# Twelve projection blocks of a hybrid encoder layer: from a two-part split with three products to TensorE's float32 form

## The edit

The twelve own-frame blocks are no longer split. Nine of them land whole in places of the ring of split pairs, the three late gates stay in the staging slots (15 blocks are still split), and TensorE multiplies all twelve in float32 with the raw own frames times the gain. For that GpSimd writes the gained own frames over the raw ones, and the raw ones are loaded a second time, later, for the residual sum. The results need no sum of two halves any more. The remaining splits are dealt out anew: GpSimd now makes the low parts of the values block and of retention blocks from the fifth on, and VectorE the rest. The first three output blocks wait for the last gate, since the gates stay in the staging slots. The diff, cut to its core:

```diff
@@ -56,35 +56,41 @@
+SPLIT = [IK, AV, AK, *range(R_KV, RG_REST)]
+STAGED = [*SPLIT, *range(RG_REST, OUT)]
+PAIR = {IK: 4, AV: 5, AK: 6, **{b: (b - R_KV) % RING for b in range(R_KV, RG_REST)}}
+WHOLE = {IQ: 0, IQ + 1: RING, IQ + 2: 1, IQ + 3: RING + 1, AQ: 4, AQ + 1: RING + 4, AQ + 2: 5, AQ + 3: RING + 5,
+         RG_FIRST: 7}
+
+
 def raw_slot(b):
-    return b % RAW_EARLY if b < OUT else (b - OUT) % RAW
+    if b in WHOLE:
+        return RAW_EARLY + WHOLE[b]
+    return STAGED.index(b) % RAW_EARLY if b < OUT else (b - OUT) % RAW
-    which = lambda i: i % RAW_EARLY if i < OUT else i % LANDINGS
-    return which(b), sum(which(i) == which(b) for i in range(b)) + 1
+    return b % LANDINGS, b // LANDINGS + 1
-    return b in (1, 3, 5, 7, 9) if b < 10 else True
+    return b == AV or b >= R_KV + 4
-    return sum(by_pool(i) == by_pool(b) for i in range(b))
+    return sum(by_pool(i) == by_pool(b) for i in SPLIT[:SPLIT.index(b)])
-    plan = {("ik", 0): [6, 7], ("iq", 0): [8], ("iq", 1): [9], ("iq", 2): [10], ("iq", 3): [11], ("ix", 2): [12],
-            ("ix", 6): [13], ("ix", 10): [14], ("ak", 0): [15], ("aq", 0): [16], ("aq", 1): [17], ("aq", 3): [18],
-            ("kv", 3): [19]}
+    plan = {("ik", 0): [AK], ("iq", 2): [R_KV], ("iq", 3): [R_KV + 1], ("ix", 2): [R_KV + 2], ("ix", 6): [R_KV + 3]}
     for m in range(PAIRS):
-        plan["kv", TILES + 2 * m + 1] = [20 + m]
-        plan["rq", m // 2] = [24, 25] if m < 2 else [26]
+        plan["kv", 2 * m + 1] = [R_KV + 4 + m]
+        plan["kv", TILES + 2 * m + 1] = [RQ + m]
     return plan
@@ -251,6 +257,7 @@
     sq_m, t_m = place_in(region, "sq_mix", [P, DC, MINE]), place_in(region, "t_mix", [P, DC, MINE])
+    x_again = place_in(region, "x_again", [P, DC, MINE])
     sq_h = t_m[:, 0]
@@ -386,15 +392,24 @@
+        def x_with_gain(k):
+            return x_gain[:, k % 2, :, 0:rows_of(k)] if k < OWN else x_raw(k)
+
+        def place_free(eng, b):
+            if R_KV <= b < R_KV + 2:
+                eng.wait_ge(q_done, PAIRS)
+            elif R_KV + 4 <= b < R_KV + 8:
+                eng.wait_ge(*((q_done, 2 * PAIRS), (q_done, 2 * PAIRS), (k_done, 6), (g_done, 1))[b - R_KV - 4])
+            elif RQ <= b < RG_REST:
+                eng.wait_ge(kv_done, TILES)
+            elif AQ <= b < AQ + 2:
+                eng.wait_ge(k_done, 3)
+            elif AQ + 2 <= b < RG_FIRST:
+                eng.wait_ge(v_done, TILES)
+
         def last_use(b):
-            if b < R_KV:
-                return ([(k_done, 3), (v_done, TILES)] + [(q_done, m + 1) for m in range(PAIRS)] + [(k_done, 6)]
-                        + [(q_done, PAIRS + m + 1) for m in range(PAIRS)] + [(g_done, 1)])[b]
-            if b < RG_REST:
-                return ((kv_done, TILES), (kv_done, KV_UNITS), (rq_done, 2))[(b - R_KV) // 4]
-            first, done = ((RG_REST - 1, g_done) if b < OUT else (OUT, m_done) if b < UP else (UP, u_done) if b < DOWN else
-                           (DOWN, d_done))
+            first, done = (OUT, m_done) if b < UP else (UP, u_done) if b < DOWN else (DOWN, d_done)
             return done, b - first + 1
@@ -413,13 +428,12 @@
             raw_landed(act, b)
-            if b >= RING:
-                act.wait_ge(*last_use(b - RING))
-            nc.scalar.activation(w[0][:, b % RING], raw(b), ACT.Copy).then_inc(w_hi, 1)
+            place_free(act, b)
+            nc.scalar.activation(w[0][:, PAIR[b]], raw(b), ACT.Copy).then_inc(w_hi, 1)
         def split_lo(eng, kind, b):
-            eng.wait_ge(w_hi, b + 1)
-            kind.tensor_tensor(w[1][:, b % RING], raw(b), w[0][:, b % RING].bitcast(F32),
+            eng.wait_ge(w_hi, SPLIT.index(b) + 1)
+            kind.tensor_tensor(w[1][:, PAIR[b]], raw(b), w[0][:, PAIR[b]].bitcast(F32),
                                ALU.subtract).then_inc(w_lo[by_pool(b)], 1)
@@ -434,9 +448,12 @@
                 which, times = landing(b)
-                if RAW_EARLY <= b < OUT + RAW_EARLY:
-                    wait_low(sp, b - RAW_EARLY)
-                elif b == OUT + RAW_EARLY:
+                if b in WHOLE:
+                    place_free(sp, b)
+                elif b < OUT:
+                    if STAGED.index(b) >= RAW_EARLY:
+                        wait_low(sp, STAGED[STAGED.index(b) - RAW_EARLY])
+                elif b == OUT:
@@ -531,8 +548,6 @@
                     act.dma_start(toep_d[:, :, 0:TOEP], repeated(toep[:], 1, NEW)).then_inc(toep_out, 16)
-            for b in (2, 3):
-                split_hi(act, b)
@@ -543,9 +558,6 @@
                 nc.scalar.activation(av[0:n, t], av_place(t)[0:n, 0:P], ACT.Copy, scale=rs_col[0:n, t:t + 1]).then_inc(v_part, 1)
-            for b in (4, 5):
-                split_hi(act, b)
-
             def split(slot):
@@ -588,8 +600,8 @@
             for m in range(PAIRS):
-                act.wait_ge(q_raw, m + 1)
-                nc.scalar.activation(qT[0][:, m], aqf[:, m, 0:P], ACT.Copy).then_inc(q_hi, 1)
+                act.wait_ge(q_done, m + 1)
+                nc.scalar.activation(qT[0][:, m], bank[iq_bank[m]][:, 0:P], ACT.Copy).then_inc(q_hi, 1)
                 split(("iq", m))
@@ -604,7 +616,7 @@
             for m in range(PAIRS):
-                act.wait_ge(q_raw, PAIRS + 2 * m + 2)
+                act.wait_ge(q_raw, m + 1)
                 nc.scalar.activation(qT[0][:, m], aqf[:, m, 0:P], ACT.Copy).then_inc(q_hi, 1)
@@ -644,7 +656,8 @@
                 nc.scalar.activation(sq_r[:, i], bank[2 + i][:, 0:2 * MINE], ACT.Square).then_inc(o_sq, 1)
-
+            act.dma_start(x_again[:, :, 0:P], a["x_p"][OWN]).then_inc(x_last[0], 16)
+            act.dma_start(x_again[:, :, P:MINE], a["x_s"]).then_inc(x_last[1], 16)
@@ -701,10 +714,12 @@
                 x_arrived(pool, k)
-                if k >= 2:
+                if k >= OWN:
+                    pool.wait_ge(x_squared, k + 1)
+                elif k >= 2:
                     pool.wait_ge(x_hi, k - 1)
                     pool.wait_ge(x_lo, k - 1)
-                nc.gpsimd.tensor_tensor(x_gain[:, k % 2, :, 0:n], x_raw(k), repeated(gains[:, 0], 2, n),
+                nc.gpsimd.tensor_tensor(x_with_gain(k), x_raw(k), repeated(gains[:, 0], 2, n),
                                         ALU.mult).then_inc(x_gained, 1)
@@ -716,16 +731,11 @@
                 power(cells, cells).then_inc(scaled, 1)
-            for b in range(2, 6):
-                if by_pool(b):
-                    split_lo(pool, nc.gpsimd, b)
-            split(*[("ik", g) for g in range(2)], *[("iq", m) for m in range(PAIRS)], *[("ix", j) for j in range(16)], ("ak", 0),
-                  *[("aq", m) for m in range(PAIRS)])
             pool.wait_ge(const_in, CONST)
@@ -948,17 +957,14 @@
             keys("ik", 0, (bank[5], bank[6], bank[7][:, P:MINE]), kiS)
-            def queries_low(m, n, new):
+            def queries_low(m, n, src, new):
                 dve.wait_ge(q_hi, n + 1)
-                nc.vector.tensor_tensor(qT[1][:, m], aqf[:, m, 0:P], qT[0][:, m].bitcast(F32), ALU.subtract).then_inc(q_lo, 1)
-                nc.vector.tensor_copy(new[:, NEW * m:NEW * (m + 1)], aqf[:, m, P:MINE]).then_inc(q_new, 1)
-
-
-            dve.wait_ge(toep_out, 16)
+                nc.vector.tensor_tensor(qT[1][:, m], src[:, 0:P], qT[0][:, m].bitcast(F32), ALU.subtract).then_inc(q_lo, 1)
+                nc.vector.tensor_copy(new[:, NEW * m:NEW * (m + 1)], src[:, P:MINE]).then_inc(q_new, 1)
+
+
             for m in range(PAIRS):
-                dve.wait_ge(q_done, m + 1)
-                nc.vector.reduce_sum(aqf[:, m], halves(bank[iq_bank[m]]), axis=AXIS_X).then_inc(q_raw, 1)
-                queries_low(m, m, iqS)
+                queries_low(m, m, bank[iq_bank[m]], iqS)
                 split(("iq", m))
@@ -988,20 +995,17 @@
+            dve.wait_ge(toep_out, 16)
             for m in range(PAIRS):
                 dve.wait_ge(q_done, PAIRS + m + 1)
-                nc.vector.reduce_sum(aqf[:, m], halves(bank[aq_bank[m]]), axis=AXIS_X).then_inc(q_raw, 1)
-                dve.wait_ge(q_raw, PAIRS + 2 * m + 1)
-                nc.vector.scalar_tensor_tensor(aqf[:, m], aqf[:, m], -1.0, rs[:, mine], ALU.mult, ALU.mult).then_inc(q_raw, 1)
-                queries_low(m, PAIRS + m, aqS)
-                split(("aq", m))
+                nc.vector.scalar_tensor_tensor(aqf[:, m], bank[aq_bank[m]][:, 0:MINE], -1.0, rs[:, mine], ALU.mult,
+                                               ALU.mult).then_inc(q_raw, 1)
+                queries_low(m, PAIRS + m, aqf[:, m], aqS)
                 select(("aq", m))
                 dve.wait_ge(g_done, m + 1)
-                nc.vector.reduce_sum(gT[:, m], halves(bank[gate_bank[m]]), axis=AXIS_X).then_inc(g_kept, 1)
-                dve.wait_ge(g_kept, 2 * m + 1)
-                nc.vector.tensor_tensor(gT[:, m], gT[:, m], rs[:, mine], ALU.mult).then_inc(g_kept, 1)
+                nc.vector.tensor_tensor(gT[:, m], bank[gate_bank[m]][:, 0:MINE], rs[:, mine], ALU.mult).then_inc(g_kept, 1)
@@ -1155,11 +1159,13 @@
```

(59 more changed lines are left out.)

## What the kernel has to compute

```python
def rms_norm(x, gain):
    xf = x.astype(jnp.float32)
    y = xf * lax.rsqrt(jnp.mean(xf * xf, axis=-1, keepdims=True) + EPS)
    return (y * gain.astype(jnp.float32)).astype(x.dtype)
...
def sparse_attend(q, qi, w, q_pos, k, v, ki, rel_bias, n_sel):
    ...
    idx = jax.nn.relu(jnp.einsum('bqhd,bsd->bqhs', qi, ki).astype(jnp.float32) * (IDX_DIM ** -0.5))
    score = jnp.einsum('bqhs,bqh->bqs', idx, w.astype(jnp.float32) * (IDX_HEADS ** -0.5))
    score = jnp.where(admissible[None], score, -jnp.inf)
    sel_score, sel = lax.top_k(score, n_sel)
    ...
    logits = jnp.einsum('bqgrd,bqkgd->bqgrk', qg, k_sel).astype(jnp.float32) * (HD ** -0.5)
    ...
def hybrid_layer(x, ...):
    a = rms_norm(x, g_pre_mix)
    proj = a @ w_in
    rq, rk, rv, rg, aq, ak, av, iq, ik, iw = jnp.split(proj, SPLIT_OFFSETS, axis=-1)
    o_ret, s_new = retention_mixer(rq, rk, rv, rg, pos, ret_s0, chunk)   # ends with silu(rg) * head_norm(o)
    o_att = sparse_attend(aq, iq, iw, pos, k_all, v_all, ki_all, rel_bias, n_sel)
    mix = jnp.concatenate([o_ret, o_att], axis=-1) @ w_out
    h = x + rms_norm(mix, g_post_mix)
    f = rms_norm(h, g_pre_ffn) @ w_up
    f = jnp.square(jax.nn.relu(f)) @ w_down
    y = h + rms_norm(f, g_post_ffn)
    return y, s_new, ak, av, ik
```

## Baseline

| what | value |
|---|---|
| profiled execution, its own time | 501.09 us |
| its span, slowest core (the others 494.8 to 496.6) | 499.3 us |
| TensorE matmul busy | 448.2 us (90%) |
| VectorE busy | 224.3 us (45%) |
| ScalarE busy | 158.9 us (32%) |
| GpSimd busy | 123.9 us (25%) |
| ScalarE copies into high parts of weights | 27 of 1045 ns |
| GpSimd subtractions into low parts of weights | 22 of 2510 ns |
| VectorE subtractions into low parts of weights, 38 to 262 us | 4 of 1219 ns |
| DMA, mean over the span | 125 GB/s |
| DMA, densest fortieth of the span | 354 GB/s |

### One profiled run, no edit

How to read it: one execution, slowest core, us unless ns; L and a number is a source line. 1 busy time by engine, 2 the same in 40 slices (tenths; PEclk the granted TensorE clock), 3 DMA queues, 4 the chain that set the end, 5 groups by cost and what they waited for, 6 DMA issues and landing times.

```text
span 499.3 us, 7492 instructions; the slowest of 8 cores (494.8 to 499.3 us)
## 1 busy us (share of the span) xinstructions
PE 448.2 (90%) x2903; PEld 379.1 (76%) x2903; DVE 224.3 (45%) x564; ACT 158.9 (32%) x272; POOL 123.9 (25%) x102
## 2 busy tenths in 40 slices
PE   0299999669899999989999999999699999999993
PEld 0179898449677767766575778889599999999993
DVE  3892365778777767877872322411421111000003
ACT  2761332533556665366411204431311111000000
POOL 3594115415342223444651500000300000000002
PEclk9999979859899999999995559999699999999997
DMA  7663524212410001111249950009668788830001
GB/s 220 199 174 118 155 93 145 88 71 74 154 33 11 2 1 43 43 42 44 84 136 216 354 214 1 1 3 311 235 207 266 261 281 261 271 141 1 1 1 47
DMA packets 23306, 62.44 MB, mean 125 GB/s; under 512 B 4824, under 2 KB 9064, under 8 KB 23272
## 3 DMA queue, kind: packets, MB, share of 16 engines
q1 hardware_dynamic: 21232, 60.37, 38.4%
q10 hardware_dynamic: 2040, 1.60, 1.2%
HBM read 60.72 MB, written 1.24 MB: 124 GB/s over the span
## 4 chain that ended last, share of the span: by engine, by line
issue 40%; DVE 7%; PE 5%; POOL 2%; ACT 2%; DVEq 0%; POOLq 0%; ACTq 0%
DVE way L909 1%; ACT junk L574 1%; PE wide L1232 1%; DVE rank L913 1%; POOL near L759 1%; POOL r_ret L715 1%; POOL r_columns L715 1%; ACT w_hi_lo L418 1%; DVE rot_b L1016 1%; PE wide L1418 1%; PE wide L1447 1%; PE wide L1449 0%; DVE mask_s L1039 0%; PE wide L1262 0%; PE wide L1425 0%
## 5 line engine op out<-in xcount | busy, mean ns | idle before, releaser
L422 POOL TENSOR_TENSOR w_hi_lo<-w_raw_early,w_hi_lo 128x1024 fp32r<-128x1024 f32 x22 | 55.1, 2510 | 53.7 <-ACT w_hi_lo L418 53.7
L1196 PE MATMUL wide<-w_hi_lo,x_hi_lo 128*128 128x512 f32 (+1 forms) x160 | 65.2, 408 | 0.0
L1197 PE MATMUL wide<-w_hi_lo,x_hi_lo 128*128 128x512 f32 (+1 forms) x160 | 63.7, 398 | 0.0
L1198 PE MATMUL wide<-w_hi_lo,x_hi_lo 128*128 128x512 f32 (+1 forms) x160 | 63.5, 397 | 0.0
L1232 PE MATMUL wide<-h_gained,w_raw_mid 128*128 128x144 f32 x384 | 51.0, 297 | 2.9 <-ACT h_gained L682 2.9
L1232 PEld LDWEIGHTS wide<-h_gained,w_raw_mid 128*128 128x128 f32 x384 | 49.9, 199 | 3.4 <-issue 2.5
L715 POOL TENSOR_TENSOR r_columns<-mean_squares,minus_half 128x1 f32<-128x1 f32 (+1 forms) x6 | 3.2, 549 | 197.7 <-DVE mean_squares L1148 197.7
L574 ACT ACTIVATE junk<-score,key 128x1024 bf16<-128x1024 f32 x32 | 36.7, 1148 | 30.0 <-DVE key L861 28.6
L1232 PE MATMUL wide<-f,w_raw_mid 128*128 128x144 f32 x304 | 38.6, 288 | 0.0
L1232 PEld LDWEIGHTS wide<-f,w_raw_mid 128*128 128x128 f32 x304 | 37.6, 190 | 0.1
L1196 PEld LDWEIGHTS wide<-w_hi_lo,x_hi_lo 128*128 128x128 f32 (+1 forms) x160 | 28.2, 176 | 9.6
(11 more groups left out here) (261 smaller groups left out, 884.8 us busy)
## 6 DMA issues: line engine op xcount, KB each, us to landing
w_raw_mid<-in_w_blocks SPq DMA_DIRECT2D x48, 512.0 KB, 5.2
w_raw_early<-in_w_blocks SPq DMA_DIRECT2D x36, 512.0 KB, 3.6
w_raw_late<-in_w_blocks SPq DMA_DIRECT2D x15, 512.0 KB, 4.8
x_in<-in_x_p SPq DMA_DIRECT2D x7, 512.0 KB, 5.4
near<-toeplitz_scratch SPq DMA_DIRECT2D x8, 128.0 KB, 5.1
x_own<-in_x_p SPq DMA_DIRECT2D x1, 512.0 KB, 8.1
barred<-in_barred SPq DMA_DIRECT2D x1, 512.0 KB, 4.8
ramp<-in_ramp ACTq DMA_DIRECT2D x1, 512.0 KB, 5.4
```

The costliest lines, as they stand in the source:

```text
L422: kind.tensor_tensor(w[1][:, b % RING], raw(b), w[0][:, b % RING].bitcast(F32), ALU.subtract).then_inc(w_lo[by_pool(b)], 1)
L1196: nc.tensor.matmul(out, lhs[0], rhs[0], start=first, stop=False)
L1197: nc.tensor.matmul(out, lhs[0], rhs[1], start=False, stop=False)
L1198: return nc.tensor.matmul(out, lhs[1], rhs[0], start=False, stop=last)
```

## Expected

The prediction took TensorE as nearly always busy where the change acts. Scores 3.5, clock 3 and tail 1, less 1 for a GpSimd split and 1 for TensorE, gave 5.5 us gained: 494 us, range 486 to 501.

## On the chip

Run time went up by 1.8%.

The changed kernel takes 509.4 us (median; 507.9 to 510.3), against 499.7 us for the kernel before on the same chip (499.5 to 502.1): a ratio of 1.018, interval 1.016 to 1.020. It is slower by 1.8%. Medians and counts of pairs in this document leave out the runs in which one die lagged behind the other by over 20 us, which kernels before and after show alike, while the intervals of ratios leave out smaller lags too.

The account below looks back on a forecast made before the run.

Parts of the forecast that it names:

- the exchange of the two forms: Twelve own-token blocks on TensorE: about 2.1 us each in float32 against 1.95 us, so no gain, perhaps 1 us lost.
- strongest way to slower: Splits moved into retention units stretch the selection chain 3 us each, late tables bind, scores win nothing: 507 us; slower 0.07.
- The scores' stage: Indexer scores: without GpSimd, VectorE loses up to 7.5 us of hold-up, gains two splits; 3.5 us off.
- The clock behind it: Attention queries behind the indexer scores, begun at clock 0.74 before: a better clock saves 3 us.
- The tail of the selection: Selection's end: about 8 us less hold-up, partly covered by TensorE; late tables put back over 4 us; 1 us gain counted.
- the 5.5 us of the sum: Whole kernel: total predicted gain, 3.5 scores + 3 clock + 1 tail - 1 GpSimd split beside the selection - 1 TensorE.

## Review

### Why the prediction was wrong

The prediction was 494 us, within 2% of before, with a range of 486 to 501. The kernel took 509.4 us against 499.7 us.

**The main cause.** The four indexer query blocks, which TensorE now multiplies in float32 form at about 67 us, bring down the granted clock of most cores to 0.81 of 2.4 GHz (1.95 GHz) at 69 to 73 us, in pairs of cores. For 160 to 163 us it does not rise above that, over the attention keys, the scores, the attention queries and the whole retention stage, where TensorE has little idle time to give. Cores that keep their clock end at a median of 492.9 us, cores that lose it at 503.9 us, and with 34 of 40 pairs losing it one of the eight is nearly always late. With these four blocks alone put back to the three products of the old form (on other weights, and with two loads that come later), no clock fell and the kernel took 499.2 us. With the float32 form kept, in its place and among the same loads, and only the low 12 bits of its operands cleared, it took 498.9 us; with the same pass over the operands that clears nothing, 507.1 us. So the loss comes from float32 products on operands with all their bits, in this place.

The Trainium skill describes such a level in "TensorE: Matmul & The Clock Gate", section "Seeing it yourself": a peak-current limiter takes a die to 13/16 of the clock, 1.95 GHz, once three of its cores run dense products, and it depends on the data. The level (0.81) and the dependence on data (507.1 against 498.9 us by one constant) agree with this case. Two things differ, and there the measurement decides: the page has the whole die fall and the level last while the load lasts, but here pairs of cores fell while others of the same die stayed at 1.00, and on the cores that fell the clock was back at 1.00 by 236 us with TensorE still fully busy.

**The step that failed.** The prediction put the exchange of the two forms at a loss of 1 us, by TensorE's time for a block alone, and counted on the clock only to rise where waits shrink. The block time was right: 64 records took 8.11 us at the full clock, 2.03 us a block. The missing step was that a busy TensorE can also lose its clock by what it multiplies, and that made this term about 10 us (509.4 us against 498.9 and 499.2 us without the fall). Nothing in the profile of before shows a clock of 0.81 behind dense work, and the later projections ran the same form in 400 to 450 us at 1.00, so the rows spoke for a free exchange. Its strongest way to slower, splits that stretch the selection chain and late tables that bind, with nothing won in the scores, to 507 us, named a near time for another reason: the scores won 4.1 us, and the cores that kept their clock were faster than before. One of its conditions came true, as the late tables did bind.

**The other terms of the sum, on the four cores of the profiled run that kept their clock.**
- The scores' stage was to lose 3.5 us once GpSimd no longer holds VectorE up. It went from 18.5 to 14.4 us, 4.1 us less, with GpSimd's 7.6 us of work there gone.
- The clock behind it was to give 3 us. It does rise earlier, but the attention queries and the first gate won only 0.1 to 2.2 us. The term was read off core 4 of before, where the clock came back to 2.4 GHz at 113 us; on cores 6 and 7 it had come back at 108 to 109 us already, and there was little to win.
- The tail of the selection was to win 1 us although the late tables would be put back by over 4 us. They were issued 2.0 to 3.3 us earlier but took 1.8 to 3.5 us longer from there to VectorE's use, so they came at the same time as before (256.3 to 261.1 us, before 257.2 to 261.6 us on the same cores), and the 5.0 to 6.3 us by which VectorE was ready earlier all became waiting. TensorE reached its first products behind the selection 4.9 to 6.4 us earlier than before, and then waited 2.3 to 4.5 us for a tile that VectorE makes behind the tables (sT_s), where it had waited at most 0.8 us. The term was wrong in its sign: in place of a gain of 1 us stands this wait.

So about the 5.5 us of the sum were there when TensorE came to the tail, and more than half of it was lost in that wait. The same shows where no core fell: with the low 12 bits cleared, the eight cores reached these products 5.5 us earlier than before on average and started them 2.6 us earlier. The median core ended at 496.0 us before, at 493.9 us with the four blocks in the old form, and at 492.9 us among the cores of the changed kernel that kept their clock. And the time is that of the slowest of eight, for which even these 2 us shrank to 0.5 us (499.2 against 499.7 us). So even without the fall the kernel would have stood within half a per cent of before. Two misses thus add up: about 10 us of clock, and some 5 us of gain that did not reach the slowest core.

**Suspects that fell.** The loads that the change brought forward run at 306 GB/s during the blocks; held back until after them, the clock still fell at 72 us and the kernel took 507.8 us. Moved behind the attention keys' columns, the same four blocks brought no core to 0.81, alone or with VectorE busy 5.00 of 5 us beside them (the kernel took 508.8 and 507.9 us there, by new waits). So neither the loads nor the neighbours explain the place; what makes 67 us worse than 84 us is open.

### What to carry to other kernels

A change of number format on TensorE that costs the same cycles is not the same work: look at the granted clock of every core, pair by pair, before reading any wait. If some cores are longer and their clock is 0.81 while TensorE is fully busy, find the first window in which it falls and what ran in front of it, and vary the operands there: one AND with a constant separated the bits of the operands from the form of the instruction. And of a gain in one stage ask what it will meet next: here VectorE came 5 us earlier to tables that came no earlier, with output weights ahead of them in the queue.

### What the runs showed of the hardware that was not expected

- TensorE's granted clock takes a level of 0.81 (1.95 GHz), between 1.2 and 2.4 GHz, while TensorE is 100% busy. It came at 69 to 73 us and left at 229 to 235 us on the cores that fell, 160 to 163 us in the traces, and ended under full load.
- It came to pairs of cores (0 and 1, 2 and 3, 4 and 5, 6 and 7) and not to whole dies: in the profiled run after, cores 0 and 1 have it and 2 and 3 not. The two cores of a pair had it equally long, to 0.2 us.
- Float32 products with full operands trip it here (11 of 16 pairs), the same products with the low 12 bits cleared hardly ever (1 of 40), those on rounded operands never (0 of 40), and the old form's three products never (0 of 36).
- The same form does not trip it everywhere: in the later projections, core 4 of before was dense in it at 1.00 (window with all engines):

```profile
400.00:450.00 50.00, 50.00 (x411) 49.93 (x411) 4.31 (x10) 3.97 (x10) 0.00 (x0) 1.00 0.72 233
```

- The fall costs far less than its 0.19 of 163 us (31 us): 11 us on a core. A core at full clock spends a part of this stretch idle (56.81 of 60 us busy on core 3) or at 0.75 in the scores' stage. And the products slow down by less than the clock: those of 512 columns in the attention keys follow each other after 0.233 us on core 3 at 1.00 and after 0.263 us on core 5 at 0.81, 13% longer.
